# A two-block transformer kernel: the last head pair's query and key panels are split by head in both softmax attentions, and the second head's slabs stand in units 24 and 25, where filler products stood

## The chip, the cores and the metric

The kernel runs on one core of a Trainium2 chip. The metric is the device time of one execution in microseconds, here the median of three runs. The engines are TensorE (PE, matrix products), VectorE (DVE), ScalarE (ACT), GpSimd (POOL) and SyncE (SP, which issues the weight loads). Each runs its own instructions in order and waits for the others by semaphores.

## What is computed

The reference is a model of two blocks on 512 tokens of width 1024, in f32. The first block has a state-space branch, a dilated attention and a gated MLP; the change doesn't touch it. The second block has two layers, each an attention and a convolutional MLP. Their attentions, cut to what matters:

```python
def diff_attention(x, ...):            # 8 heads, two scores maps each
    q, k, v = split(x @ w_qkv)
    logits = einsum(q, k) + bias; masked where the key is later
    p = softmax(logits)
    attn = p[:, 0] - lam * p[:, 1]
    o = rms_norm(einsum(attn, v)) * (1 - lambda_init)
    return o @ w_o

def forgetting_attention(x, ...):      # 16 heads of 64, taken two at a time
    logits = einsum(x @ w_q, k) + decay; masked where the key is later
    p = softmax(logits)
    return einsum(p, v) @ w_o
```

The queries are taken in blocks of 128; a block sees only the keys up to its own end, so its row of scores is 128, 256, 384 or 512 wide.

## The kernel before

**Weights and slabs.** Weights stream from HBM in the order of the list `STREAM`. A panel is 256 output columns wide; it comes in slabs of 256 KB, each of two 128-row chunks (`K1024` is four such slabs). SP loads a slab into one of eight raw slots, POOL splits it into a high and a low part (L603, L605) in one of four slots, and TensorE multiplies: three products for each chunk and half panel (high x high, high x low, low x high). A slab of a q or k panel is 12 products of 512 columns (L655), one of a v panel 24 products of 256 columns (L639). `PAN` and `SLB` give a panel's and a slab's number in the stream; panels alternate between two pairs of PSUM banks, so a panel may start when the panel two before it has been evicted.

**Units.** An attention is cut into 32 units: 8 tiles (a head, or two heads of 64) of four query blocks. Unit u is block u % 4 of tile u // 4; two tiles make a pair, and pair j has its own q, k and v panel. `order2` (L246) writes out by hand one order of steps, which each of TensorE, VectorE and ScalarE walks through and picks its own work from: S(u) scores (TensorE), M(u) bias, row maximum (VectorE) and exponential (ScalarE), D(u) the normaliser and, in the first attention, the difference of the two maps (VectorE), T(u) transposes (TensorE) and their copy to SBUF (ScalarE, in the second attention VectorE too), V(u) the product with v (TensorE), W(u) its eviction. Once in four units Y, Z and X normalise and transpose a finished tile (Y loads another ScalarE table, and the next exponential loads the first one back). O(t) and L(t) write the high and low part of the finished tile t into `opA_hi` and `opA_lo`, which the output projection (`awo`, `bwo`) reads. In a unit u TensorE has T(u), S(u + 2), V(u), and slabs stand before and behind V(u).

**Waits that matter here.** S(u) waits for `sc_ready` of M(u - 1) (the two score banks are one buffer) and, at a pair's first unit, for the evictions of the pair's q and k panels (L966). T(u) waits for D(u) in the first attention and for the exponential of M(u) in the second, where for rows of 384 and 512 the second half of T(u) also waits for W(u - 1). V(u) waits for T(u)'s copy, which on ScalarE stands behind the exponential of M(u + 1). T behind an X waits for ScalarE's copy of X. O waits until the last v slab, which reads `opA_hi`, has been multiplied (L1415).

**Where slabs stand.** During pair j the 12 slabs of pair j + 1 are spread over the eight units: for the last pair two in each of units 16 to 19 (q, then k) and one in each of units 20 to 23 (v). In units 26 to 31 one slab of the first two panels of the output projection stands in each. In units 24 and 25 there is none; T there is preceded by `keep_warm(WARM_UNIT, 2)`, seven products of the mask with the identity (bf16, 512 columns, L758) whose result nobody reads. The eviction of a panel ("epi", `qkv2`) stands on VectorE one unit later, behind D.

Of the kernel before, what the change touches and what calls it, by code (L numbers as in the profile page):

```python
# [11 lines left out]
ALU = mybir.AluOpType  # L12
AX = mybir.AxisListType

P = 128
S = 512
NB = S // P
D = 1024
# [4 lines left out]

WARM_FACTORS, WARM_RESIDUAL, WARM_UNIT = 2, 12, 7
WARM_START = 6
# [57 lines left out]
STREAM += [("gates", 8, K1024), ("ao", 4, K512), ("mix", 4, K1024), ("ffn1", 2 * FP, K1024), ("down1", 4, K2816)]  # L83
STREAM += [((n, j), 1, K1024) for j in range(PAIRS) for n in ("q2", "k2", "v2")]
STREAM += [("awo", 4, K1024), (("fin", 0), 2 * FP, K1024), (("fout", 0), 4, K2816)]
STREAM += [(k, 1, K1024) for k in (("k3", 0), "f", ("v3", 0), ("q3", 0))]
STREAM += [((n, j), 1, K1024) for j in range(1, PAIRS) for n in ("q3", "k3", "v3")]
STREAM += [("bwo", 4, K1024), (("fin", 1), 2 * FP, K1024), (("fout", 1), 4, K2816)]
# [149 lines left out]
def order2(names):  # L238

    project = "awo" if names[0] == "q2" else "bwo"
    out = [("S", 0), ("M", 0), ("D", 0)]  # L246
    late = []
    for j in range(PAIRS):
        fill = [("slab", (n, j + 1), 0, h) for n in names for h in range(4)] if j < PAIRS - 1 else []
        if j == 0:  # L250
            lead, fill = fill[:2], fill[2:]
        for n in range(9 - 2 * (j == 0), len(fill) + 3, 2):
            fill.insert(n, None)
        if j == PAIRS - 1:

            fill = [None] * 2 + [("slab", project, n, k) for k in range(3) for n in range(2)]
        for u in range(8 * j, 8 * j + 8):
            if u < 31:
                out.append(("M", u + 1))

            out += (lead + [("S", 1)]) * (u == 0) + [("W", u - 1)] * (u > 0 and names[0] == "q3") + [("T", u)]
            if u < 30:
                out.append(("S", u + 2))
            out += [("W", u - 1)] * (u > 0 and names[0] != "q3")
            if u % NB == 2 and u > NB and names[0] == "q2":
                out.append(("Z", (u - 5) // NB))
            if u > 24:
                out.append(("L", u - 25))
            if u < 31:
                out.append(("D", u + 1))  # L270
            out += late
            late = []
            done = (u - 5) // NB
            if u % NB == 1 and u > NB and names[0] == "q2":
                out.append(("Y", done))
            for part in ("V", "X"):
                if part == "X" and u % NB == 2 and u > NB and names[0] == "q2":
                    out.append(("X", done))
                if fill and (j < PAIRS - 1 or part == "X"):
                    t = fill.pop(0)  # L280
                    out += [t] * (t is not None)
                    if t is not None and t[1] != project and t[3] == len(K1024) - 1:
                        late = [("epi", t[1], t[2])]
                if part == "V":
                    out += [("X", done)] * (u % NB == 2 and u > NB and names[0] == "q3") + [("V", u)]
            if u in range(24, 31):
                out.append(("O", u - 24))
    return out + [("W", 31)] + [("Y", 7), ("Z", 7)] * (names[0] == "q2") + [("X", 7), ("O", 7), ("L", 7)]
# [4 lines left out]
def build(nc, I, out):  # L293
    ctx = ExitStack()
    with ctx:
# [204 lines left out]
        def source(key, panel, i):  # L500

            name = key if isinstance(key, str) else key[0]
            a = None if isinstance(key, str) else key[1]
            flat = (panel + 2 * i) * PANEL
            twin = panel % 2, (panel // 2 + i) * PANEL
            if name in ("C", "B", "xs", "z"):
# [15 lines left out]
            if name in ("q2", "k2", "v2"):  # L522
                return W["a_w_qkv_2"], 0, ("q2", "k2", "v2").index(name) * D + a * PANEL, PANEL
            if name in ("k3", "v3"):
                return W["w_kvf_2"], 0, ("k3", "v3").index(name) * D + a * PANEL, PANEL
            if name == "q3":
                return W["b_w_q_2"], 0, a * PANEL, PANEL
            if name == "f":
                return W["w_kvf_2"], 0, 2 * D, BH
            return W[{"ao": "w_att_out", "mix": "w_mix_out", "down1": "w_ffn_down", "awo": "a_w_o_2", "bwo": "b_w_o_2",  # L530
                      "fout": f"ffn_w_out_2_{a}"}[name]], 0, flat, PANEL

        def psum_fm(key, panel, m):
# [17 lines left out]
        def _(sp):  # L551
# [3 lines left out]
            def fetch_slab(key, panel, k, i):  # L555
                w, c0, col, n = source(key, panel, i)
                c0, chunks = c0 + sum(SPLIT[key][:k]), SPLIT[key][k]
                s = place(key, panel, k, i)

                wait(sp, slab_split, s + 2 * len(SPLIT[key]) * i - RAW + 1)  # L560
                cols = slice(col, col + n) if isinstance(col, int) else bass.ds(col, n)
                sp.dma_start(raw[s % RAW][:, 0:chunks, 0:n], w[:, c0:c0 + chunks, cols]).then_inc(w_loaded[s % RAW], 16)

# [53 lines left out]
        def _(pe):  # L617
# [11 lines left out]
            def chunk(key, panel, s, c, k, total, gate=None):  # L629
# [12 lines left out]
                if gate is not None:  # L642
# [8 lines left out]
                    return last  # L651
                for m in range(1 if name in ("dt", "f") else 2):
# [305 lines left out]
            def attention(names, fox):  # L958
                u_base = 32 * fox

                def scores(u):
                    tile, qb = u // NB, u % NB
                    j, hh = tile // 2, tile % 2
                    width, q0 = (qb + 1) * P, qb * P
                    if qb == 0 and hh == 0:
                        pe.wait_ge(evicted, 2 * (max(PAN[(names[0], j)], PAN[(names[1], j)]) + 1))  # L966
                    if u == 0:
# [12 lines left out]
                for tok in order2(names):  # L980
# [15 lines left out]
                    elif kind in "TV":  # L996
# [3 lines left out]
                        if kind == "T":  # L1000
                            wait(pe, oT_ready, tiles)
                            if fox and u == 0:
                                pe.wait_ge(c_ready, 1)
                            if u in (24, 25):
                                keep_warm(WARM_UNIT, 2)
                            if fox:
# [70 lines left out]
        def _(act):  # L1077
# [296 lines left out]
            def softmax_units(names, fox):  # L1374
                for tok in order2(names):
# [82 lines left out]
        def _(dve):  # L1458
# [557 lines left out]
            def qkv2(key):  # L2016
                name, j = key
                if name[0] == "v":
                    values_panel(key, v2[j % 2], 0)
                    return  # L2020
                done(key, 0)
                for m in range(2):

                    if name[0] == "q":
                        V.scalar_tensor_tensor(q2[j % 2][:, m, :], psum_fm(key, 0, m), 0.125, rstd_bc[:], ALU.mult, ALU.mult).then_inc(evicted, 1)
                    else:
                        V.tensor_tensor(k2[j % 2][:, m, :], psum_fm(key, 0, m), rstd_bc[:], ALU.mult).then_inc(evicted, 1)

# [159 lines left out]
```

## Time and profile before

| | |
|---|---|
| median of 3 runs | 2502.64 us (2501.11 to 2504.43) |
| profiled execution, its time | 2503.3 us |
| profiled execution, span of its instructions | 2501.5 us |
| TensorE busy | 2456.6 us (98%) |
| VectorE, ScalarE, POOL busy | 1339.2, 751.0, 1612.2 us |
| mean granted TensorE clock | 0.996 of full speed |

The span goes from the first to the last instruction. An engine's busy time is the sum of its instructions; a busy TensorE can still be slowed by a lower clock. Windows give for a stretch its start and end, its length, the busy time and instructions of PE, PEld (weight load), DVE, ACT and POOL, the mean granted TensorE clock (1.00 is full speed), the DMA share and GB/s; the timeline gives each instruction with its start, its duration and what ended the idle time ahead of it. Ends of matmuls are modelled, so that two in a row overlap on paper; what a group of them costs is read from the starts. The first attention of the second block runs from about 1240 to 1432 us, the second from about 1885 to 2092 us.

### The profile page before, as it was taken

To read this page: it belongs to the slowest core of one execution; us is meant where nothing else is said; L and a number is where in the kernel's file an instruction comes from. 1 tells how busy PE (TensorE), PEld (TensorE's weight loads), DVE (VectorE), ACT (ScalarE), POOL (GpSimd) and SP (SyncE) were. 2 spreads that over 40 slices of the span, in tenths; PEclk is the share of its full clock that TensorE was granted. 3 is DMA by queue.
4 is the path that set the end of the run, shared out by engine and by line. 5 is a ranking of instruction groups with operands and counts; after the bars stand their busy time and mean duration, and the time that the engine had idled before them with its cause. 6 is when DMAs were issued, how large, how long until landed. Compare 5 with 4: busy or idle time off the path is not lost.

```text
span 2501.5 us, 38183 instructions
## 1 busy us (share of the span) xinstructions
PE 2456.6 (98%) x13292; PEld 2020.8 (81%) x13292; DVE 1339.2 (54%) x2028; ACT 751.0 (30%) x1397; POOL 1612.2 (64%) x1548
## 2 busy tenths in 40 slices
PE   9999999999999999999999899999999999999998
PEld 7888888888878888888777688888877777888886
DVE  8777675444326333311555559885173334788822
ACT  3564552011232211100344534332042233433300
POOL 8755666755447777776644368887773434788874
PEclk9999999999999999999999999999999999999999
DMA  5433434322223333333322133333222212333331
GB/s 165 127 96 104 114 103 131 97 72 71 69 68 118 93 97 96 97 97 91 114 64 64 43 85 96 96 97 98 85 84 90 72 64 68 89 96 97 97 97 62
DMA packets 235795, 229.28 MB, mean 92 GB/s; under 512 B 15808, under 2 KB 228288, under 8 KB 235672
## 3 DMA queue, kind: packets, MB, share of 16 engines
q1 hardware_dynamic: 212224, 204.72, 28.4%
q10 hardware_dynamic: 23448, 22.84, 3.1%
q8 instruction: 87, 1.43, 0.2%
q14 instruction: 36, 0.29, 0.0%
HBM read 225.29 MB, written 4.84 MB: 92 GB/s over the span
## 4 chain that ended last, share of the span: by engine, by line
PE 90%; DVE 5%; ACT 3%; issue 1%; DMA 0%; POOL 0%; DVEq 0%; ACTq 0%; SPq 0%; POOLq 0%
PE PS L655 53%; PE PS L639 8%; PE PS L646 5%; PE PS L647 5%; PE PS L650 5%; PE PS L730 3%; PE AUX L972 2%; PE AUX L938 1%; PE AUX L919 1%; PE AUX L1016 1%; PE AUX L1028 1%; PE AUX L1033 1%; DVE cacc L1558 1%; PE AUX L876 1%; PE AUX L764 0%
## 5 line engine op out<-in xcount | busy, mean ns | idle before, releaser
L605 POOL TENSOR_TENSOR wlo<-raw,whi 128x512 fp32r<-128x512 f32 x772 | 1059.8, 1373 | 64.4
L603 POOL TENSOR_SCALAR whi<-raw 128x512 fp32r<-128x512 f32 x772 | 554.5, 718 | 798.7 <-issue 438.9
L655 PE MATMUL PS<-opA_hi,whi 128*128 128x512 f32 x1312 | 522.8, 398 | 1.6 <-DVE cu L1549 0.9
L655 PE MATMUL PS<-opA_hi,wlo 128*128 128x512 f32 x1312 | 511.7, 390 | 0.0
L655 PE MATMUL PS<-opA_lo,whi 128*128 128x512 f32 x1312 | 511.1, 390 | 0.0
L655 PEld LDWEIGHTS PS<-opA_hi,whi 128*128 128x128 f32 x1312 | 246.4, 188 | 58.9 <-issue 4.7
L655 PEld LDWEIGHTS PS<-opA_hi,wlo 128*128 128x128 f32 x1312 | 246.2, 188 | 52.8
L655 PEld LDWEIGHTS PS<-opA_lo,whi 128*128 128x128 f32 x1312 | 246.7, 188 | 49.3 <-issue 1.2
L1980 DVE SCALAR_TENSOR_TENSOR facc<-fu,vec,facc 128x512 f32<-128x512 f32 x176 | 216.8, 1290 | 15.8 <-ACT facc L1361 15.8
L646 PE MATMUL PS<-opA_hi,whi 128*128 128x512 f32 x560 | 221.2, 395 | 1.8 <-DVE XT L1847 0.8
L647 PE MATMUL PS<-opA_hi,wlo 128*128 128x512 f32 x560 | 218.6, 390 | 0.0
L639 PE MATMUL PS<-whi,opA_hi 128*128 128x256 f32 x704 | 205.7, 292 | 1.2 <-DVE v L1740 1.2
L639 PE MATMUL PS<-whi,opA_lo 128*128 128x256 f32 x704 | 198.9, 283 | 0.0
L639 PE MATMUL PS<-wlo,opA_hi 128*128 128x256 f32 x704 | 198.9, 283 | 0.0
L655 PE MATMUL PS<-hid_hi,whi 128*128 128x512 f32 x480 | 186.7, 389 | 0.0
L655 PE MATMUL PS<-hid_lo,whi 128*128 128x512 f32 x480 | 186.7, 389 | 0.0
L655 PE MATMUL PS<-hid_hi,wlo 128*128 128x512 f32 x480 | 186.7, 389 | 0.0
L650 PE MATMUL PS<-opA_lo,whi 128*128 128x512 f32 x560 | 172.7, 389 | 0.0
L639 PEld LDWEIGHTS PS<-whi,opA_hi 128*128 128x128 f32 x704 | 134.6, 191 | 8.9 <-issue 4.9
L639 PEld LDWEIGHTS PS<-whi,opA_lo 128*128 128x128 f32 x704 | 134.8, 191 | 1.4 <-issue 1.2
L639 PEld LDWEIGHTS PS<-wlo,opA_hi 128*128 128x128 f32 x704 | 134.6, 191 | 0.0
L1935 DVE COPY branch<-PS 128x512 f32<-128x512 f32 x32 | 21.0, 687 | 204.4 <-PE PS L655 140.4
(320 smaller groups left out, 3826.7 us busy)
## 6 DMA issues: line engine op xcount, KB each, us to landing
raw<-in_w_in_dram SPq DMA_DIRECT2D x184, 256.0 KB, 2.8
raw<-in_ffn_w_in_dram SPq DMA_DIRECT2D x176, 256.0 KB, 2.8
raw<-in_ffn_w_out_dram SPq DMA_DIRECT2D x88, 256.0 KB, 2.7
raw<-in_a_w_qkv_dram SPq DMA_DIRECT2D x48, 256.0 KB, 2.7
raw<-in_w_ffn_gate_dram SPq DMA_DIRECT2D x44, 256.0 KB, 2.8
raw<-in_w_ffn_up_dram SPq DMA_DIRECT2D x44, 256.0 KB, 2.8
raw<-in_w_ffn_down_dram SPq DMA_DIRECT2D x44, 256.0 KB, 2.9
acs_row<-acs_dram ACTq DMA_DIRECT2D x16, 512.0 KB, 5.7
```

The source lines that it names most:

```text
L603: nc.gpsimd.tensor_scalar(whi[slot][:], raw[raw_slot][:], 1.0, 1.0, ALU.mult, ALU.mult).then_inc(w_high, 1)
L605: nc.gpsimd.tensor_tensor(wlo[slot][:], raw[raw_slot][:], whi[slot][:].bitcast(F32), ALU.subtract).then_inc(slab_split, 1)
L639: last = nc.tensor.matmul(psum_tm(key, panel)[:, t, :], a, b[:, c, :], start=t % 2 == 0 and k + n == 0, stop=k == total - 1 and n == 2, sk ...
L646: nc.tensor.matmul(psum_fm(key, panel, m), ah, hi[:, k, :], start=k == 0, stop=False)
L647: nc.tensor.matmul(psum_fm(key, panel, m), al, hi[:, k, :], start=False, stop=False)
L650: last = nc.tensor.matmul(psum_fm(key, panel, m), wh[:, c, m * P:(m + 1) * P], lo[:, k, :], start=False, stop=k == total - 1)
L655: last = nc.tensor.matmul(psum_fm(key, panel, m), a, b[:, k, :], start=k + n == 0, stop=k == total - 1 and n == 2)
L730: last = nc.tensor.matmul(psum_fm(key, panel, m), a, b[:, n0, :], start=n0 + n == 0, stop=n0 == SLAB * nk - 1 and n == 2)
L876: last = nc.tensor.matmul(AUX[q, 2, h * HD:(h + 1) * HD], M[:, u % 2, h, q], xdt[:, u % 2, h * HD:(h + 1) * HD], start=True, stop=True)
L919: nc.tensor.matmul(AUX[:, bank, 0:width], q1[j][:, 2 * gi + hh, q0:q0 + P], k1[j][:, 2 * gi + hh, k0:k0 + width], start=True, stop=False)
L972: last = nc.tensor.matmul(AUX[:, e, 0:width], q2[j % 2][rows, hh, q0:q0 + P], k2[j % 2][rows, hh, 0:width], start=True, stop=True)
L1980: V.scalar_tensor_tensor(facc[:, j, :], fu[:, j, tap:tap + S], col("ffn_conv_w_2", 132 * l + 44 * tap + FT * half + m + 2 * i), facc[:, j, ...
```

## The change

It does the same in both attentions.

- The last pair's q and k panels are split by head: four panels of 128 columns, (q, 3, 0), (k, 3, 0), (q, 3, 1), (k, 3, 1), in place of two of 256. A slab of such a panel (`K_HEAD`) holds four chunks of 128 columns, 256 KB as before; the raw, high and low slots are only seen in another shape (`by_head`). A panel has two slabs of 12 products each and is evicted by one VectorE instruction in place of two, which counts for both.
- The order in the stream becomes q and k of the first head, v, q and k of the second head. In units 16 and 17 stand the two slabs of q and of k of the first head, in 18 and 19 two slabs of v each, in 20 to 23 none, and in units 24 and 25 two slabs of q and of k of the second head, one ahead of V and one behind it.
- The filler products of units 24 and 25 are gone.
- The first unit of the last tile (28) waits for its own q and k panels. Within the last pair an eviction stands at the head of the next unit, ahead of M.
- O(0) and O(1) move from units 24 and 25 to unit 26, behind T, and L(0) and L(1) into unit 26 ahead of D(27); O waits for the last slab of (k, 3, 1).

```diff
-WARM_FACTORS, WARM_RESIDUAL, WARM_UNIT = 2, 12, 7
+WARM_FACTORS, WARM_RESIDUAL = 2, 12
...
+K_HEAD = (2 * SLAB,) * (D // P // (2 * SLAB))
+def last_pair(names):
+    j = PAIRS - 1
+    q, k, v = names
+    return [((q, j, 0), 1, K_HEAD), ((k, j, 0), 1, K_HEAD), ((v, j), 1, K1024), ((q, j, 1), 1, K_HEAD), ((k, j, 1), 1, K_HEAD)]
+def ready_key(name, j, hh):
+    return (name, j, hh) if j == PAIRS - 1 else (name, j)
...
-        fill = [("slab", (n, j + 1), 0, h) for n in names for h in range(4)] if j < PAIRS - 1 else []
+        if j < PAIRS - 2:
+            fill = [("slab", (n, j + 1), 0, h) for n in names for h in range(4)]
+        else:
+            fill = [("slab", k, 0, h) for k, _, c in last_pair(names)[:3] for h in range(len(c))]
...
-            fill = [None] * 2 + [("slab", project, n, k) for k in range(3) for n in range(2)]
+            fill = [("slab", k, 0, h) for k, _, c in last_pair(names)[3:] for h in range(len(c))]
+            fill += [t for k in range(3) for n in range(2) for t in (None, ("slab", project, n, k))]
...
+            if j == PAIRS - 1:
+                out += late
+                late = []
             if u < 31:
                 out.append(("M", u + 1))
...
+            if u == 26:
+                out += [("O", 0), ("O", 1)]
...
-            if u > 24:
-                out.append(("L", u - 25))
+            if u > 25:
+                out += [("L", 0)] * (u == 26) + [("L", u - 25)]
...
-                if fill and (j < PAIRS - 1 or part == "X"):
+                if fill:
...
-            if u in range(24, 31):
+            if u in range(26, 31):
                 out.append(("O", u - 24))
...
-                sp.dma_start(raw[s % RAW][:, 0:chunks, 0:n], w[:, c0:c0 + chunks, cols]).then_inc(w_loaded[s % RAW], 16)
+                slot = by_head(raw[s % RAW]) if n == P else raw[s % RAW][:, 0:chunks, 0:n]
+                sp.dma_start(slot, w[:, c0:c0 + chunks, cols]).then_inc(w_loaded[s % RAW], 16)
...
-                    if qb == 0 and hh == 0:
-                        pe.wait_ge(evicted, 2 * (max(PAN[(names[0], j)], PAN[(names[1], j)]) + 1))
+                    if qb == 0 and (hh == 0 or j == PAIRS - 1):
+                        pe.wait_ge(evicted, 2 * (max(PAN[ready_key(n, j, hh)] for n in names[:2]) + 1))
...
-                            if u in (24, 25):
-                                keep_warm(WARM_UNIT, 2)
...
-                        act.wait_ge(slab_done, slab_end((names[2], PAIRS - 1), 0))
+                        act.wait_ge(slab_done, slab_end((names[1], PAIRS - 1, 1), 0))
...
-                for m in range(2):
-
+                for m in key[2:] or range(2):
+                    ps = psum_fm(key, 0, m if len(key) == 2 else 0)
```

## Rows read from the trace of the kernel before

**Rows 1.** Page of the profile, part 1: busy time and instructions of each engine.
```profile
PE 2456.6 (98%) x13292; PEld 2020.8 (81%) x13292; DVE 1339.2 (54%) x2028; ACT 751.0 (30%) x1397; POOL 1612.2 (64%) x1548
```

**Rows 2.** Windows, units 20 to 23 and 24 to 26, first and second attention.
```profile
1365.65:1387.15 21.50, 20.72 (x155) 17.23 (x153) 12.62 (x40) 10.92 (x32) 9.46 (x10) 1.00 0.19 61
1387.15:1403.05 15.90, 11.44 (x55) 7.78 (x54) 11.62 (x37) 10.40 (x28) 0.00 (x0) 0.89 0.07 18
2023.63:2047.42 23.79, 23.57 (x232) 19.06 (x231) 9.84 (x39) 7.36 (x21) 9.45 (x10) 1.00 0.21 74
2047.42:2062.00 14.58, 13.24 (x102) 8.67 (x101) 7.34 (x28) 6.98 (x19) 0.00 (x0) 0.88 0.06 20
```

**Rows 3.** Windows of the first attention around its lowered clock.
```profile
1394.00:1398.00 4.00, 1.05 (x7) 0.86 (x8) 2.69 (x8) 3.65 (x9) 0.00 (x0) 0.95 0.00 0
1398.00:1402.00 4.00, 4.00 (x17) 3.53 (x17) 2.05 (x9) 1.97 (x6) 0.00 (x0) 0.63 0.02 4
```

**Rows 4.** Chain that ended last, units 18 to 20: start us, us, what.
```profile
1359.20 2.99 PE PS L655 x12
1363.08 2.74 PE PS L655 x12
1366.77 3.06 PE PS L639 x24
```

**Rows 5.** Timeline, TensorE, first attention: start us, us, engine, line, operation, idle before.
```profile
1379.17 0.60 PE L993 MATMUL AUX<-ident,osb 128*128 128x128 f32 x4
1380.54 0.66 PE L1016 MATMUL AUX<-ident,dif 128*128 128x128 f32 x4 [0.78 <-ACT oT L1413]
...
1385.64 1.67 PE L758 MATMUL AUX<-mask,ident_bf 128*128 128x512 bf16 x7
...
1394.03 0.49 PE L972 MATMUL AUX<-k,q 64*128 64x128 f32 x4 [0.61 <-DVE bstat L2054]
1397.44 1.56 PE L1033 MATMUL AUX<-v,pT 128*128 128x128 f32 x6 [2.92 <-ACT pT L1403]
```

**Rows 6.** Timeline, VectorE, first attention: evictions of k and v, then M26 and M27.
```profile
1365.85 1.29 DVE L2027 TENSOR_TENSOR k<-PS,rstd_bc 128x512 f32<-128x512 f32 x2 [1.20 <-PE PS L655]
...
1387.43 1.66 DVE L1740 TENSOR_SCALAR v<-PS,rstd_col 128x256 f32<-128x256 f32 x4
1389.00 0.55 DVE L2054 CUSTOM_DVE_ANT_0 sc<-AUX,tbias 128x384 f32<-128x384 f32 x1
...
1392.67 0.68 DVE L2054 CUSTOM_DVE_ANT_0 sc<-AUX,tbias 128x512 f32<-128x512 f32 x1
```

**Rows 7.** Timeline, ScalarE, first attention: exponentials of M26 and M27 and between.
```profile
1390.28 0.61 ACT L1389 ACTIVATE sc<-sc,bstat 128x384 f32<-128x384 f32 x1 [1.74 <-DVE bstat L2057]
...
1392.16 1.28 ACT L1410 ACT_TABLE_LOAD   x1
...
1393.57 0.61 ACT L1417 ACTIVATE opA_hi<-oT 128x512 fp32r<-128x512 f32 x1
...
1395.49 0.72 ACT L1389 ACTIVATE sc<-sc,bstat 128x512 f32<-128x512 f32 x1
...
1396.92 0.47 ACT L1403 ACTIVATE pT<-AUX 128x384 f32<-128x384 f32 x1
```

**Rows 8.** Timeline, second attention: S23, T23, M27, second half of T26, X5.
```profile
2028.90 1.13 PE L972 MATMUL AUX<-k,q 64*128 64x512 f32 x4
...
2039.75 1.36 PE L1016 MATMUL AUX<-ident,sc 128*128 128x128 f32 x8
...
2052.62 0.69 DVE L2054 CUSTOM_DVE_ANT_0 sc<-AUX,negc 128x512 f32<-128x512 f32 x1 [0.93 <-PE AUX L975]
...
2054.61 0.55 PE L1016 MATMUL AUX<-ident,sc 128*128 128x128 f32 x3 [0.94 <-DVE osb L2081]
...
2056.20 0.98 PE L993 MATMUL AUX<-ident,osb 128*128 128x128 f32 x4 [0.41 <-ACT pT L1403]
```

**Rows 9.** Page of the profile, part 6: loads by line, KB each, median us to landing.
```profile
raw<-in_a_w_qkv_dram SPq DMA_DIRECT2D x48, 256.0 KB, 2.7
```

More of the change, by code:

```diff
@@ L83 @@
 STREAM += [("gates", 8, K1024), ("ao", 4, K512), ("mix", 4, K1024), ("ffn1", 2 * FP, K1024), ("down1", 4, K2816)]
-STREAM += [((n, j), 1, K1024) for j in range(PAIRS) for n in ("q2", "k2", "v2")]
+K_HEAD = (2 * SLAB,) * (D // P // (2 * SLAB))
[5 more added lines that the diff above has]
+    return (name, j, hh) if j == PAIRS - 1 else (name, j)
+STREAM += [((n, j), 1, K1024) for j in range(PAIRS - 1) for n in ("q2", "k2", "v2")] + last_pair(("q2", "k2", "v2"))
 STREAM += [("awo", 4, K1024), (("fin", 0), 2 * FP, K1024), (("fout", 0), 4, K2816)]
 STREAM += [(k, 1, K1024) for k in (("k3", 0), "f", ("v3", 0), ("q3", 0))]
-STREAM += [((n, j), 1, K1024) for j in range(1, PAIRS) for n in ("q3", "k3", "v3")]
+STREAM += [((n, j), 1, K1024) for j in range(1, PAIRS - 1) for n in ("q3", "k3", "v3")] + last_pair(("q3", "k3", "v3"))
 STREAM += [("bwo", 4, K1024), (("fin", 1), 2 * FP, K1024), (("fout", 1), 4, K2816)]
@@ L278, in order2 @@
                     out.append(("X", done))
-                if fill and (j < PAIRS - 1 or part == "X"):
+                if fill:
                     t = fill.pop(0)
                     out += [t] * (t is not None)
-                    if t is not None and t[1] != project and t[3] == len(K1024) - 1:
+                    if t is not None and t[1] != project and t[3] == len(SPLIT[t[1]]) - 1:
                         late = [("epi", t[1], t[2])]
@@ L504, in source @@
             flat = (panel + 2 * i) * PANEL
+            head = key[2] * P if len(key) == 3 and a == PAIRS - 1 else 0
+            width = P if len(key) == 3 and a == PAIRS - 1 else PANEL
             twin = panel % 2, (panel // 2 + i) * PANEL
@@ L522, in source @@
             if name in ("q2", "k2", "v2"):
-                return W["a_w_qkv_2"], 0, ("q2", "k2", "v2").index(name) * D + a * PANEL, PANEL
+                return W["a_w_qkv_2"], 0, ("q2", "k2", "v2").index(name) * D + a * PANEL + head, width
             if name in ("k3", "v3"):
-                return W["w_kvf_2"], 0, ("k3", "v3").index(name) * D + a * PANEL, PANEL
+                return W["w_kvf_2"], 0, ("k3", "v3").index(name) * D + a * PANEL + head, width
             if name == "q3":
-                return W["b_w_q_2"], 0, a * PANEL, PANEL
+                return W["b_w_q_2"], 0, a * PANEL + head, width
             if name == "f":
@@ L531, in source, with by_head @@
                       "fout": f"ffn_w_out_2_{a}"}[name]], 0, flat, PANEL
+        def by_head(slab):
+            return slab[:].rearrange("p c n -> p (c n)").rearrange("p (c n) -> p c n", n=P)
         def psum_fm(key, panel, m):
@@ L651, in chunk @@
                     return last
-                for m in range(1 if name in ("dt", "f") else 2):
+                one_head = SPLIT[key] == K_HEAD
+                if one_head:
+                    wh, wl = by_head(wh), by_head(wl)
+                for m in range(1 if name in ("dt", "f") or one_head else 2):
                     ah, al = wh[:, c, m * P:(m + 1) * P], wl[:, c, m * P:(m + 1) * P]
@@ L2016, in qkv2 @@
             def qkv2(key):
-                name, j = key
+                name, j = key[:2]
                 if name[0] == "v":
@@ L2021, in qkv2 @@
                 done(key, 0)
-                for m in range(2):
+                for m in key[2:] or range(2):
+                    ps = psum_fm(key, 0, m if len(key) == 2 else 0)
                     if name[0] == "q":
-                        V.scalar_tensor_tensor(q2[j % 2][:, m, :], psum_fm(key, 0, m), 0.125, rstd_bc[:], ALU.mult, ALU.mult).then_inc(evicted, 1)
+                        V.scalar_tensor_tensor(q2[j % 2][:, m, :], ps, 0.125, rstd_bc[:], ALU.mult, ALU.mult).then_inc(evicted, len(key) - 1)
                     else:
-                        V.tensor_tensor(k2[j % 2][:, m, :], psum_fm(key, 0, m), rstd_bc[:], ALU.mult).then_inc(evicted, 1)
+                        V.tensor_tensor(k2[j % 2][:, m, :], ps, rstd_bc[:], ALU.mult).then_inc(evicted, len(key) - 1)
             def softmax_units(names, fox):
```

## Prediction

> **What bounds the kernel now.** I read the busy shares first: TensorE is busy 98% of 2501.5 us [rows 1], so a change is worth what it takes out of that queue, less the idle time that it opens there. Next I cut both attentions at the T steps of units 20, 24 and 27 and read the busy time in each stretch [rows 2]. Units 20 to 23 last 21.50 us in the first attention and 23.79 us in the second, and TensorE is idle in 0.78 and 0.22 us of them. Units 24 to 26 last 15.90 and 14.58 us with 4.46 and 1.34 us idle, although 14 filler products stand there, and the granted clock is 0.89 and 0.88. So the softmax chain of VectorE and ScalarE is covered where a weight slab stands in each unit and shows where none does. The clock's two rows name what goes before a fall: TensorE has 1.05 us of work in four, then the mean clock of the next four is 0.63, that is mostly the 1.2 GHz level [rows 3]. What that costs is the missing share: 0.11 of 15.90 and 0.12 of 14.58, 1.75 us in each attention.
>
> **What is removed.** Two calls of seven filler products. One call holds TensorE 1.51 us (1385.64 to the transpose at 1387.15, where the stretch of rows 2 ends) [rows 2, 5], so 3.0 us in each attention and 6.0 in all. They lie on TensorE's own path. With full cover of the softmax chain the change would give just that.
>
> **What is moved.** A q or k slab costs 2.99 and 2.74 us, 2.87 on the mean, a v slab 3.06 [rows 4]; the 24 slabs of the two last pairs stay 24, with as many products of 512 columns. Split by head, four q and k slabs leave units 17 to 23 and stand in 24 and 25, the four v slabs come forward into 18 and 19, two in each. As v slabs take the place of k slabs there, these two units grow by 4 x 0.12 = 0.5 us (0.4 in the second attention). Units 20 to 23 are left with **no slab at all**, where each had one. SP's loads and POOL's splits follow the slabs' order; present units 18 and 19 hold two slabs each at the durations of rows 4 with no wait for a split, so these queues keep pace in 24 and 25 too, and I cost them at nothing (the price without that cover is the last rival). What the slabs covered must be worked out step by step.
>
> **Units 20 to 23, first attention.** T20 starts at 0. VectorE takes the v epilogue at 0.2 (the k epilogue now starts 0.2 behind its T20) [rows 2, 6] and needs 1.57 us for it (1387.43 to M26 at 1389.00), so M22 starts at 1.8. From one M to the next there are 3.67 us (1389.00 to 1392.67): the exponentials of M22 and D22 lie between [rows 6]. M23 starts at 5.4, and S24 can follow 1.36 later, at 6.8 (1392.67 to 1394.03) [rows 5, 6]. ScalarE starts M22's exponentials 1.28 behind M22, at 3.05, and reaches Y4's table load 1.88 later, at 4.9 [rows 6, 7]. From that load to M23's exponentials there are 3.33 us with one copy of L1417, 0.63 to the next start, which the change takes out of here: 2.7, so 7.6. The exponentials take 1.43 to T22's copy, and V22 follows 0.52 behind that: 9.6 [rows 5, 7]. V22 takes 0.7 (half of 1.56 at the lower clock), X4 to T23 1.37 (1379.17 to 1380.54) [rows 5], and T23 to T24 takes the present 5.10 less its slab of 3.0, 2.1, and 0.1 for T23's copy, which now waits for the exponentials: T24 at 13.9. Against 21.50 this is **-7.6 us**, where 12.2 of v slabs and 1.5 of a filler call leave: 6.1 come back as idle time.
>
> **The same, second attention.** M22 at 1.75, S23 at 2.8, its 1.13 us and a hand-over put M23 at 4.2 [rows 6, 8]. The second half of T22 waits for W21 behind M23: 1.99 us (2052.62 to 2054.61), 6.2. X4 comes 3.58 us after M23 (2052.62 to 2056.20), 7.8 [rows 8]. T23 follows 1.4 later as above, and T24 3.2 after T23 (2039.75 to 2047.42, less 1.5 of fillers and 3.0 of slab) [rows 2, 8]: 12.4. Against 23.79: **-11.4 us**. 12.2 and 1.5 leave here too, and 2.3 come back; without a table load the gaps are shorter.
>
> **Units 24 to 26.** S26 starts at 0.25, the slabs of q at 1.1, and V24 lies between: end at 7.0. Then the **new wait**: VectorE has the q epilogue in front of M26, and it can't start before the slab ends. It starts 0.2 later and takes half of 1.29 [rows 6], M26 starts at 7.8, and S27, 384 columns wide, comes 1.1 later (1.36 for 512) at 8.9. TensorE has only T25 meanwhile and waits 1.6 us. The two slabs of k end at 16.0 and the wait comes again: M27 at 16.85, S28 at 18.2. V26 needs M27's exponentials and a copy behind them, 1.28 and 0.26 for the wider rows, 1.43 and 0.52: 20.3. V26, X5 and a slab of the projection end at 24.1, where T27 starts. O0 and O1 move behind T26's copy and L0 and L1 behind them; with 0.61 us for a copy [rows 7] O1 ends at 21.3 and L1 at 22.1, while the slab's second chunk wants them at 22.7. D27 stands behind L1 on VectorE and ends at 23.3, 0.8 before T27. These are hidden; were X5 0.8 us earlier, they would show. The same in the second attention: M26 at 8.3, S27 9.4, k ends 16.9, M27 17.7, second half of T26 19.7, X5 21.3, T27 at 25.6. Against the present stretches: 24.1 - 15.90 = **+8.2** and 25.6 - 14.58 = **+11.0**, with the changed kernel at the full clock and the present one with its 1.75 us.
>
> **The clock in the changed kernel.** Between 16.4 and 20.3 (first) and 17.3 and 21.3 (second) TensorE has one score step to do, as little as in the stretch before the fall [rows 3]. I take one fall in each, 1.7 us. Units 20 to 23 of the first attention have a like gap: from 5.1 to 9.6 two short steps. For a fall there the bounds are 0 and 1.7; I take 1.2, since X4's wait (0.78 us now) [rows 5] lies within. In the second attention the longest gap there is 1 us, so I take none; a fall would cost 1.0.
> The Trainium skill speaks against this change here: "TensorE: Matmul & The Clock Gate", section "What's actually happening", has the throttled state as the default, which activity releases. The trace agrees with it as far as rows 3 go; no run here shows yet what half-filled units do. By that rule each new wait could bring a fall, and it stands as the rival below.
>
> **Sum.** First: 0.5 - 7.6 + 8.2 + 1.7 + 1.2 = +4.0. Second: 0.4 - 11.4 + 11.0 + 1.7 + 0 = +1.7. Together +5.7 us. The profiled execution took 2503.3 us, 1.8 over its span and 0.7 over the median 2502.64; 2503.3 + 5.7 - 0.7 = 2508.3. My steps are read to 0.1 us and some twenty of them are chained, so each attention may be off by 1.0.
>
> **Rivals.**
> *The clock stays up.* The waits come as worked out and no gap lowers the clock: 1.1 and 0.0, so +1.1 and 2503.7. For it: the present units 24 and 25 with idle of 0.9 and 0.6 pass at full clock. Against it: rows 3.
> *More falls.* The 1.6 and 1.4 us waits ahead of S27 and units 20 to 23 of the second attention bring three falls more, 1.7 + 1.7 + 1.0 = 4.4: 2512.7. This is what the skill's rule named above would make of it.
> *The gaps of units 20 to 23 close* (the other side). Place: the transposes and products of these units. If the chain ran ahead while units 16 to 19 are dense, so that VectorE's M and ScalarE's exponentials are done a unit earlier, the idle time of 6.1 and 2.3 us and the fall of 1.2 go: 5.7 - 9.6 = -3.9, or 2498.7. It decides from 5.7 us: if the two stretches are together shorter than 26.3 (13.9 + 12.4) by that, the change is no loss. Against it: S of unit u+2 can't start before M of u+1, so the chain never leads by over two units. Only with still shorter waits at S27 and S28 does it pass 0.2%.
> *It doesn't do what it says.* The split panels arrive in runs of 128 columns, 512 bytes, where they are 1024 now, and could come late. A slab of 256 KB lands in 2.7 us now [rows 9]; twice that is 5.4, but eight slots are fetched ahead and units 20 to 23 use none. Bounds 0 and, for the first slab of four panels waiting those 2.7 us, 10.8: 2519. I take 0.
>
> **How the numbers follow.** A measurement of this kernel tells about 0.2%, 5.0 us, from no change. Forecast 0.45 (2506 to 2511, with 0.12 of it under 2507.6); clock stays up 0.20 (no change); more falls 0.20 (slower); gaps close 0.10, half of it faster; late weights 0.05, of which 0.04 slower. Faster 0.05, same 0.12 + 0.20 + 0.05 + 0.01 = 0.38, slower 0.33 + 0.20 + 0.04 = 0.57. The range takes in the clock that stays up and the further falls: 2502 to 2513.5.
>
> **What would show it.** In the changed trace: T20 to T24 of 13.9 to 15 and some 12.4 us, TensorE idle there by 5 to 7 and 2 to 4 us, V22 waiting for ScalarE's copy; S27 and S28 waiting for VectorE, 1.4 to 1.8 us each; T24 to T27 near 25.8 and 27.3 us; two or three stretches of lower clock in the place of two; all else, the 1365 us before and everything from T27 on, shifted only. It is wrong if units 20 to 23 show little idle time, if M26 doesn't wait for the q epilogue, or if the clock holds.

## The result and the profile after

The changed kernel takes 2512.63 us (median of 5 runs, 2511.11 to 2515.73) against 2502.64: ratio 1.004, interval 1.0029 to 1.0051. It is slower by 10.0 us where 5.7 were forecast. The direction and the place were right, the size was not.

The profiled execution took 2515.5 us, with a span of 2513.7. First the page's busy shares of the changed kernel, which answer to [rows 1]:

```profile
PE 2462.4 (98%) x13264; PEld 2023.5 (81%) x13264; DVE 1338.5 (53%) x2028; ACT 751.1 (30%) x1397; POOL 1613.8 (64%) x1548
```

28 matmuls fewer, the filler products, and yet 5.8 us *more* busy time on TensorE, with a mean granted clock of 0.991 where it was 0.996. That sum is one of this execution: a second profile of the changed kernel, further down, has 2455.1 us. What stays from profile to profile is seen in windows of the changed kernel. They are cut at the T steps of units 16, 20, 24 and 27, first attention, then second (columns as in [rows 2]):

```profile
1337.59:1367.61 30.02, 30.02 (x196) 25.49 (x195) 16.28 (x48) 11.17 (x32) 15.17 (x16) 1.00 0.22 63
1367.61:1384.65 17.04, 11.18 (x53) 7.46 (x51) 10.40 (x38) 10.46 (x31) 1.88 (x2) 0.76 0.12 31
1384.65:1411.43 26.78, 21.81 (x96) 15.96 (x96) 12.29 (x38) 10.96 (x30) 7.60 (x8) 0.90 0.13 39
1999.84:2032.76 32.92, 32.92 (x276) 27.28 (x273) 10.96 (x43) 7.36 (x21) 14.50 (x15) 1.00 0.25 79
2032.76:2045.57 12.81, 10.74 (x131) 6.79 (x129) 8.79 (x35) 6.03 (x18) 1.89 (x2) 1.00 0.22 68
2045.57:2072.28 26.71, 22.98 (x145) 16.66 (x143) 8.71 (x31) 8.07 (x23) 7.60 (x8) 0.94 0.12 40
```

The kernel before has 29.56, 21.50, 15.90 and 32.46, 23.79, 14.58 us there (the second, third, fifth and sixth are [rows 2]). The first attention goes from 66.96 to 73.84 us, the second from 70.83 to 72.44: together +8.5. The worst row is the second: the clock is 0.76 over units 20 to 23, and TensorE has work in 11.18 of 17.04 us. Two windows of the changed kernel isolate the lowered stretch, ahead of it and in it:

```profile
1371.00:1376.40 5.40, 2.33 (x15) 1.16 (x11) 3.48 (x11) 5.34 (x13) 0.00 (x0) 0.99 0.19 51
1376.40:1386.60 10.20, 8.52 (x32) 5.73 (x32) 5.05 (x21) 5.22 (x20) 0.00 (x0) 0.50 0.00 1
```

TensorE had 2.33 us of work in 5.4, then stood at 1.2 GHz for 10.2 us, far longer than the fall of [rows 3], and on into unit 24, which starts at 1384.65. The timeline of TensorE in the changed kernel (start us, us, line, operation, idle ahead of it) gives the waits, first in units 20 to 23 of the first attention, then in units 25 to 27:

```profile
1370.47 1.13 PE L1006 MATMUL AUX<-k,q 64*128 64x512 f32 x4 [1.11 <-DVE bstat L2086]
1372.29 0.71 PE L1065 MATMUL AUX<-v,pT 128*128 128x128 f32 x4 [0.68 <-ACT pT L1435]
...
1374.49 0.49 PE L1006 MATMUL AUX<-k,q 64*128 64x128 f32 x4 [0.70 <-DVE bstat L2086]
1377.30 1.65 PE L1065 MATMUL AUX<-v,pT 128*128 128x128 f32 x6 [2.32 <-ACT pT L1435]
1378.74 1.06 PE L1027 MATMUL AUX<-ident,osb 128*128 128x128 f32 x4
1380.58 1.11 PE L1048 MATMUL AUX<-ident,dif 128*128 128x128 f32 x4 [0.78 <-ACT oT L1445]
```

```profile
1394.40 1.13 PE L1006 MATMUL AUX<-k,q 64*128 64x512 f32 x4 [1.59 <-DVE bstat L2086]
...
1403.82 0.49 PE L1006 MATMUL AUX<-k,q 64*128 64x128 f32 x4 [1.84 <-DVE bstat L2086]
1405.86 0.94 PE L1065 MATMUL AUX<-v,pT 128*128 128x128 f32 x6 [1.54 <-ACT pT L1435]
```

These are the waits that were forecast: V22 for ScalarE's copy, S27 and S28 for VectorE. The last one answers to the 2.92 us of [rows 5]. VectorE's timeline shows why S27 waits: the eviction of q stands ahead of M26 and can't start before the slab ends.

```profile
1392.70 0.69 DVE L2057 SCALAR_TENSOR_TENSOR q<-PS,rstd_bc 128x512 f32<-128x512 f32 x1 [6.49 <-PE PS L689]
1393.31 0.55 DVE L2086 CUSTOM_DVE_ANT_0 sc<-AUX,tbias 128x384 f32<-128x384 f32 x1
```

VectorE idles 6.49 us with M26 ready to run behind that eviction.

### The profile page after: what moved, and what is told of

Read it like the earlier page. It is cut to its first block, busy times and chain, and to the rows that moved or that the text cites. A ratio compares the mean times of both kernels' runs of the same rounds, so it can differ in the third digit from the quotient of the medians.

```text
span 2513.7 us, 38145 instructions
## 1 busy us (share of the span) xinstructions
PE 2462.4 (98%) x13264; PEld 2023.5 (81%) x13264; DVE 1338.5 (53%) x2028; ACT 751.1 (30%) x1397; POOL 1613.8 (64%) x1548
## 4 chain that ended last, share of the span: by engine, by line
PE 90%; DVE 5%; ACT 3%; issue 1%; DMA 0%; DVEq 0%; ACTq 0%
PE PS L689 53%; PE PS L670 8%; PE PS L677 5%; PE PS L678 5%; PE PS L681 5%; PE PS L764 3%; PE AUX L1006 2%; PE AUX L972 1%; PE AUX L953 1%; PE AUX L1060 1%; PE AUX L1048 1%; PE AUX L1065 1%; DVE cacc L1590 1%; PE AUX L910 1%; PE AUX L962 0%
```

## The experiments

Theory: two new holes in the cover, each with a fall of the clock. Units 20 to 23 have no slab (A), and in units 24 and 25 the eviction stands ahead of M (B). Rivals: the split panels themselves cost time (short DMA runs, more hand-overs); or the filler products were needed where they stood. Each experiment's time is compared with the kernel before on the same chip (2502.46 us for the first four, 2501.84 for the next three). The table has the six stretches of each profiled execution, read like the windows above, their sum against the 137.79 us of before, and the difference of the medians.

| | 16-20 | 20-24 | 24-27 | 16-20 | 20-24 | 24-27 | sum | stretches | median |
|---|---|---|---|---|---|---|---|---|---|
| before | 29.56 | 21.50 | 15.90 | 32.46 | 23.79 | 14.58 | 137.79 | | |
| after | 30.02 | 17.04 | 26.78 | 32.92 | 12.81 | 26.71 | 146.28 | +8.5 | +10.0 |
| e1_spread | 19.57 | 19.99 | 27.00 | 21.89 | 22.31 | 26.83 | 137.59 | -0.2 | +1.6 |
| e2_m_first | 30.02 | 17.03 | 20.81 | 32.93 | 12.80 | 22.19 | 135.78 | -2.0 | +2.6 |
| e3_both | 19.58 | 19.98 | 20.50 | 21.89 | 22.31 | 22.23 | 126.49 | -11.3 | -11.0 |
| e4_gaps_filled | 30.02 | 14.17 | 25.91 | 32.92 | 12.81 | 27.26 | 143.09 | +5.3 | +7.2 |
| e5_no_fillers | 29.56 | 19.98 | 17.66 | 32.47 | 22.26 | 12.81 | 134.74 | -3.1 | -0.5 |
| e6_split_only | 29.57 | 21.49 | 15.68 | 32.47 | 23.77 | 13.05 | 136.03 | -1.8 | +1.5 |
| e7_all_filled | 30.02 | 14.17 | 24.34 | 32.92 | 12.80 | 25.71 | 139.96 | +2.2 | +5.8 |

**Hole A closed: one slab in each of units 16 to 23.** From the changed kernel:

```diff
+        if j == PAIRS - 2:
+            fill = [t for slab in fill for t in (slab, None)]
-        for n in range(9 - 2 * (j == 0), len(fill) + 3, 2):
+        for n in range(9 - 2 * (j == 0), len(fill) + 3 if j < PAIRS - 2 else 0, 2):
...
-            if j == PAIRS - 1:
+            if u > 24:
                 out += late
                 late = []
```

> The changed kernel with one part altered: the eight slabs of the last pair that were packed two to a unit into units 16 to 19 stand one to a unit in 16 to 23, and v is evicted behind D25 again as in the kernel before. Theory of the empty units: the waits of units 20 to 23 (5.9 us in the first attention, 2.0 us in the second) and the lower clock there (0.76 over 17.04 us, 4 us) go, some waits of 0.8 us at the copy of X stay; the units 24 to 26 keep their waits. About 12 us less than the changed kernel, near 2501, T20 to T24 near 20 and 22 us at a clock of 1.00. Rival, the waits in front of S27, S28 and V26 are the loss: T20 to T24 longer by the slabs, waits elsewhere, 2509 to 2513. Rival, the split panels are the loss (their slabs or loads cost more): 2512 as before.

Measured 2504.10 us, ratio 1.0006, interval 0.9997 to 1.0015. Units 16 to 23 and the start of 24 run at full clock; of the 8.4 us gained on the changed kernel, 7.5 lie in the first attention's units 16 to 24 (47.06 to 39.56). S27, S28 and V26 wait 1.59, 1.84 and 1.54 us, to the hundredth as in the changed kernel: hole B doesn't depend on A. The median missed the forecast by some 3 us. The profile can't say why, since the profiled execution, at 2501.31 us the shortest of its eleven, met it. Windows ahead of V26 and around it show something else:

```profile
1386.40:1395.00 8.60, 6.35 (x34) 4.99 (x32) 3.95 (x12) 4.12 (x9) 3.79 (x4) 1.00 0.17 55
1395.00:1402.00 7.00, 5.87 (x19) 5.09 (x20) 4.89 (x16) 4.38 (x14) 0.00 (x0) 0.51 0.13 40
```

The fall in unit 26 lasts 7 us here, where that of the kernel before lies within some 4 [rows 3], although the same steps follow the gap: V26, X5 and a slab. So the length of a fall isn't set by the steps behind it alone.

**Hole B closed: M ahead of the eviction.** From the changed kernel:

```diff
-            if j == PAIRS - 1:
-                out += late
-                late = []
             if u < 31:
                 out.append(("M", u + 1))
+            if u > 24:
+                out += late
+                late = []
```

> The changed kernel with one part altered: in units 25 and 26 VectorE does M26 and M27 ahead of the evictions of q and k, where the changed kernel has them behind. Theory of the new waits: S27's 1.6 and 1.4 us go, S28's 1.8 and the second half of T26's 2.4 us shrink to some 0.4 (one eviction behind the slab), V26 and X5 no longer wait for the exponentials of M27 (1.5 and some 0.3 us), and no clock falls in unit 26: about 7 us of waits and 2 to 3 us of clock less, near 2502 to 2504, with units 20 to 23 as long as in the changed kernel. Rival, only the empty units 20 to 23 matter and TensorE would wait in 24 to 26 for something else: 2511 to 2513.

Measured 2505.09 us, ratio 1.0009, interval 1.0 to 1.0018, 1 us beyond the forecast's end. VectorE's timeline in this run: M26 now starts 1.49 us behind T24 (1384.70) where it was 8.66, and the eviction of q follows the slab as before.

```profile
1386.19 0.55 DVE L2086 CUSTOM_DVE_ANT_0 sc<-AUX,tbias 128x384 f32<-128x384 f32 x1
...
1392.15 0.69 DVE L2057 SCALAR_TENSOR_TENSOR q<-PS,rstd_bc 128x512 f32<-128x512 f32 x1 [4.72 <-PE PS L689]
```

S27 and V26 wait for nothing, S28 waits 0.53 us for the eviction of k that it needs itself, and no fall is left in units 24 to 26 (20.81 and 22.19 us, clock 0.99 and 1.00, the 0.99 being the end of A's lowered stretch). Hole A is unchanged: 17.03 us.

**Both closed.** The two edits together.

> The alterations of the two kernels above together: slabs one to a unit in 16 to 23, and M26 and M27 ahead of the evictions of q and k. If the empty units and the order of the evictions are two separate losses, their gains add: 12 and 9 us less than the changed kernel, near 2491 to 2494, below the kernel before. If both only move one loss on (the chain of VectorE and ScalarE being the bound through units 16 to 27), the sum is smaller: 2498 to 2502.

Measured **2491.45 us** (2489.87 to 2491.61), ratio 0.9953, interval 0.994 to 0.9967: 11 us under the kernel before and 21 under the changed one. Windows of this run, T16 to T20, T24 and T27, first and second attention:

```profile
1335.95:1355.53 19.58, 18.80 (x101) 14.08 (x99) 13.16 (x43) 10.92 (x32) 7.60 (x9) 1.00 0.18 55
1355.53:1375.51 19.98, 19.20 (x148) 16.54 (x147) 12.48 (x39) 10.92 (x32) 7.56 (x9) 1.00 0.16 53
1375.51:1396.01 20.50, 19.41 (x96) 14.59 (x95) 13.75 (x39) 10.35 (x25) 8.98 (x10) 1.00 0.19 64
1983.77:2005.66 21.89, 21.68 (x180) 15.44 (x177) 9.72 (x39) 7.35 (x21) 7.54 (x9) 1.00 0.22 73
2005.66:2027.97 22.31, 22.09 (x227) 18.36 (x225) 8.35 (x35) 7.36 (x21) 7.55 (x9) 1.00 0.22 72
2027.97:2050.20 22.23, 21.32 (x146) 15.59 (x143) 9.75 (x35) 7.33 (x19) 8.75 (x9) 1.00 0.19 60
```

The clock is full in all six, and TensorE's idle time in them is 4.0 us, where the kernel before has 6.8. Of the 11.3 us, 2.8 are that idle time; the other 8.5 are busy time: the 28 filler products (4 calls of 1.51 us, 6.0) and, as I read the rest, the low clock of the two units 26. In the stretches the edits nearly add (8.7 and 10.5 us off the changed kernel alone, 19.8 together); in the medians they give 8.4 and 7.4 alone and 21.0 together. Why the medians don't add is not settled. What lies outside the six stretches differs as well: 2361.9, 2367.5 and 2363.2 us in the profiles of these three runs, 2367.4 in that of the changed kernel, and it is part of every median.

**Is it the clock or the wait? Unread products in the gaps of units 20 to 23, first attention.** Nothing else changes; the waits stand.

```diff
+                gaps = {("S", 23): 5, ("V", 21): 3, ("T", 22): 1, ("S", 24): 3, ("V", 22): 10, ("T", 23): 3}
+                unread = 2 * (PAN[(names[1], PAIRS - 1, 0)] % 2) + 1
                 for tok in order2(names):
                     kind, u = tok[0], tok[1]
+                    for _ in range(0 if fox else gaps.get((kind, u), 0)):
+                        nc.tensor.matmul(PS[:, unread, :], ident_bf[:], mask1[:, 0:S], start=True, stop=True)
```

> The changed kernel with products that nobody reads put into the waits of units 20 to 23 of the first attention alone: 5 ahead of S23, 3 of V21, 1 of T22, 3 of S24, 10 of V22 and 3 of T23, of 0.216 us each, about as long as those waits. It takes the clock apart from the waits. If the slow T20 to T24 (17.0 us against 13.9 worked out at the full clock) is the clock: 14 to 14.5 us at a clock of 1.00, and about 3 us less than the changed kernel, near 2509.5. If it is the chain of VectorE and ScalarE: 17 us as before and 2512.5, or more where a product delays a step.

Measured 2509.65 us, ratio 1.0027, interval 1.0016 to 1.0038. The window T20 to T24 of this run:

```profile
1366.42:1380.59 14.17, 13.74 (x76) 7.23 (x76) 10.06 (x38) 9.70 (x28) 1.88 (x2) 1.00 0.11 36
```

```profile
1376.11 0.94 PE L1069 MATMUL AUX<-v,pT 128*128 128x128 f32 x6
```

With 25 products *more* the stretch is 2.87 us shorter and the clock full. V22, the line below the window, starts 9.69 us behind T20 in both kernels; everything saved comes behind it. So the chain is 14.17 us long and the low clock costs 2.87.

**Were the fillers on the path? The kernel before with none in units 24 and 25.**

```diff
-WARM_FACTORS, WARM_RESIDUAL, WARM_UNIT = 2, 12, 7
+WARM_FACTORS, WARM_RESIDUAL, WARM_UNIT = 2, 12, 0
```

> The kernel before without its two calls of seven filler products in each attention; nothing of the computation is left out. My prediction put these products on TensorE's own path, 1.51 us a call, 6.0 us in all; by that the kernel gets 6 us faster, 2496.5 us, and units 24 to 26 last 13 to 14 us in place of 15.90 in the first attention. The rival: the eviction of v, M26, M27 and the exponentials behind them set the end of these units in the kernel before, and none of them waits for a filler product. Then the products stood in time that the chain needs anyway: 2502.5, units 24 to 26 stay near 15.9 us and TensorE's idle time there grows by what the products took; with one more lowered stretch of the clock in each attention it is 2504 to 2506.

Measured 2501.36 us, ratio 0.9996, interval 0.9987 to 1.0005. In the first attention T20 to T27 takes 37.64 us where it took 37.40. T24 comes 1.52 us earlier, and unit 24 gives it back. VectorE and TensorE in this run:

```profile
1388.63 1.66 DVE L1740 TENSOR_SCALAR v<-PS,rstd_col 128x256 f32<-128x256 f32 x4
1390.20 0.55 DVE L2054 CUSTOM_DVE_ANT_0 sc<-AUX,tbias 128x384 f32<-128x384 f32 x1
```

```profile
1390.38 0.46 PE L1033 MATMUL AUX<-v,pT 128*128 128x128 f32 x2 [2.43 <-DVE v L1740]
...
1398.63 1.65 PE L1033 MATMUL AUX<-v,pT 128*128 128x128 f32 x6 [2.93 <-ACT pT L1403]
```

The low clock of unit 26 lasts longer than with the fillers [rows 3]:

```profile
1395.80:1402.60 6.80, 3.97 (x14) 3.63 (x15) 3.56 (x12) 4.49 (x12) 0.00 (x0) 0.50 0.00 0
```

Even so M26 starts 23.35 us behind T20 (1366.85), V26 31.78; in the kernel before it is 23.35 and 31.79 [rows 2, 5, 6]. The eviction of v, M26, M27 and V26 set these units, and no filler product is in that chain. In the second attention T20 to T27 falls from 38.37 to 35.07 us, 1.5 in front of T24, the rest with the lowered clock of unit 26, which this profile doesn't show there. The rival holds for the first attention, the prediction's step for half of the second.

**Does the split itself cost? All slabs where the kernel before has them.** The changed kernel with the stream's order q, q, k, k, v and the `order2`, filler products and O of the kernel before:

```diff
-    return [((q, j, 0), 1, K_HEAD), ((k, j, 0), 1, K_HEAD), ((v, j), 1, K1024), ((q, j, 1), 1, K_HEAD), ((k, j, 1), 1, K_HEAD)]
+    return [((q, j, 0), 1, K_HEAD), ((q, j, 1), 1, K_HEAD), ((k, j, 0), 1, K_HEAD), ((k, j, 1), 1, K_HEAD), ((v, j), 1, K1024)]
...
```

> The split by head alone: four panels of 128 columns in the stream's order q, q, k, k, v, their slabs at the positions of the kernel before (two in each of units 16 to 19, one in each of 20 to 23), with the filler products in units 24 and 25, and evictions, O and L where they stood. If only the place of the slabs matters, the split costs nothing: 2502.5, within 1.5 us of the kernel before, and no slab of L689 waits for a split. Rival: panels that arrive in runs of 512 bytes, or twice as many bank hand-overs between TensorE and VectorE, cost time: 2505 us or more, with idle time ahead of the first slab of a panel.

Measured 2503.29 us, ratio 1.0004, interval 0.9995 to 1.0013. T16 to T20 is 29.57 and 32.47 us against 29.56 and 32.46, T20 to T24 21.49 and 23.77 against 21.50 and 23.79. In its place the split costs nothing that these stretches show. From T27 of the second attention to the end this profile takes 441.56 us, where the three of the kernel before have 439.51 or 439.52, with a clock of 0.91 between 2118 and 2136 us that is 1.00 there. The split alone doesn't force that: the run with one slab to a unit and the one with both holes closed hold it too and have 439.52 and 439.51.

**All gaps filled: the case "the clock stays up".** The run with the filled gaps, with more products in units 24 to 26 and in the second attention:

```diff
-                gaps = {("S", 23): 5, ("V", 21): 3, ("T", 22): 1, ("S", 24): 3, ("V", 22): 10, ("T", 23): 3}
+                gaps = {("S", 27): 7, ("S", 28): 8, ("V", 26): 7}
+                if not fox:
+                    gaps.update({("S", 23): 5, ("V", 21): 3, ("T", 22): 1, ("S", 24): 3, ("V", 22): 10, ("T", 23): 3})
+                else:
+                    gaps = {("S", 27): 6, ("T2", 26): 10}
...
```

(`T2` is the place ahead of the second half of T.)

> The changed kernel with products that nobody reads in every wait of the last two tiles: those of the run that filled units 20 to 23 of the first attention, and more ahead of S27 (7), S28 (8) and V26 (7) there and of S27 (6) and the second half of T26 (10) in the second attention. It measures the case that the prediction called 'the clock stays up'. Theory: the waits stay as long as they are, the clock's falls go, 1.7 us for each of the two units 26 beside the 3.0 already seen: 2506 us, or 2503.7 by the prediction's own sum for that case; T24 to T27 of 24.1 and 25.6 us. Rival: the lowered clock is not what makes these units long, and the products only delay the steps behind them: 2509.6 or above.

Measured 2507.66 us, ratio 1.0023, interval 1.0013 to 1.0033: between the 2506 of the theory and the 2509.6 of its rival. Windows of this run, T20 to T24 and T27, first and second attention:

```profile
1365.55:1379.72 14.17, 13.79 (x77) 7.22 (x76) 10.05 (x38) 9.70 (x28) 1.89 (x2) 1.00 0.11 34
1379.72:1404.06 24.34, 24.15 (x119) 16.59 (x118) 11.28 (x36) 10.98 (x30) 7.60 (x8) 1.00 0.14 44
2023.12:2035.92 12.80, 10.74 (x130) 6.79 (x128) 8.78 (x35) 6.02 (x18) 1.89 (x2) 1.00 0.22 70
2035.92:2061.63 25.71, 25.02 (x161) 17.14 (x159) 8.65 (x31) 7.95 (x23) 7.60 (x8) 1.00 0.14 42
```

Full clock everywhere, and the lengths are those of the prediction's chain: 13.9, 24.1, 12.4 and 25.6 us. TensorE waits for the same steps as long as ever, now with unread products in the gaps. So the forecast's waits were right; of the +8.5 us of the stretches 6.3 go with the clock, and +2.2 stay. The median, however, says +5.8 where these stretches say +2.2.

**Are the falls of the clock in every execution?** The kernels before (twice), after and with all gaps filled, each profiled once more.

> The kernel before, unchanged, profiled a second time. My sum took both lowered stretches of unit 26 (1.75 us in each attention) as a fixed part of the kernel before. If that is right, they stand here again: T24 to T27 of 15.9 and 14.6 us. The rival: a fall there comes in some executions only, as those in other stretches of the program seem to; then one or both are missing, T24 to T27 is 14.2 to 15.7 and about 13.0 us, and the changed kernel loses up to 3.4 us more against it than one pair of profiles says.

> The kernel before a third time, with the same two expectations: fixed falls give 15.9 and 14.6 us again, falls by chance a mixture.

> The changed kernel, unchanged, profiled a second time. If the half-filled units 20 to 23 of the first attention always bring the lowered clock, T20 to T24 is 17.0 us again, and the falls of unit 26 stand again (26.8 and 26.7 us). If they come by chance, T20 to T24 lies between 14.2 and 17.

> The kernel with products in every wait of the last tiles, profiled a second time, since its first profile was the shortest of its executions and its median lay 2.9 us above. If these attentions are sound, T20 to T24 and T24 to T27 are again 14.2, 24.3, 12.8 and 25.7 us with no lowered clock there, and what the median has more stands as lowered stretches elsewhere. The rival: the falls of units 20 to 26 come back in other executions in spite of the products.

Measured in single profiled executions 2504.78, 2504.94, 2510.92 and 2506.50 us. Windows T20 to T24 and T27, first and second attention; first the kernel before (second profile), then the changed kernel:

```profile
1367.20:1388.70 21.50, 20.72 (x155) 17.23 (x153) 12.63 (x40) 10.92 (x32) 9.49 (x10) 1.00 0.20 61
1388.70:1404.57 15.87, 11.42 (x54) 7.82 (x53) 11.61 (x37) 10.40 (x28) 0.00 (x0) 0.89 0.05 17
2025.16:2048.93 23.77, 23.56 (x232) 19.05 (x231) 9.84 (x39) 7.36 (x21) 9.47 (x10) 1.00 0.22 73
2048.93:2063.48 14.55, 13.21 (x103) 8.69 (x101) 7.33 (x28) 6.98 (x19) 0.00 (x0) 0.88 0.06 20
```

```profile
1366.33:1383.37 17.04, 11.18 (x52) 7.47 (x51) 10.39 (x38) 10.46 (x31) 1.88 (x2) 0.72 0.09 28
1383.37:1409.65 26.28, 21.31 (x95) 16.10 (x95) 12.29 (x38) 10.96 (x30) 7.59 (x8) 0.92 0.13 40
2028.70:2041.50 12.80, 10.74 (x131) 6.78 (x129) 8.78 (x35) 6.03 (x18) 1.89 (x2) 1.00 0.22 73
2041.50:2068.70 27.20, 23.05 (x145) 16.84 (x143) 8.65 (x31) 7.95 (x23) 7.60 (x8) 0.94 0.13 39
```

The third profile of the kernel before has 21.49, 15.87, 23.77 and 14.53 us, the kernel with all gaps filled 14.18, 24.31, 12.80 and 25.74. So the falls at these places come in each of two or three profiles of a kernel, and the rival, that they come by chance, doesn't hold there, with one exception: the split-only run, whose order is that of the kernel before, lacks the fall of the second attention's unit 26 (13.05 us in place of 14.6). At other places falls do come in some executions only. A window early in the program, in the first and the second profile of the kernel before:

```profile
163.00:167.00 4.00, 3.28 (x28) 3.31 (x29) 4.00 (x7) 3.58 (x7) 0.10 (x1) 1.00 0.22 71
```

```profile
163.00:167.00 4.00, 3.30 (x17) 3.33 (x18) 4.00 (x7) 3.19 (x6) 0.09 (x1) 0.57 0.21 69
```

That is code which no kernel here changes.

## Why the prediction was right in direction and short in size

Point by point, with the stretches of both profiles of the changed kernel (the second in brackets):

- **Units 16 to 19**, forecast +0.5 and +0.4: measured +0.46 and +0.46. Right, but partly by luck: the 0.12 us a slab behind it doesn't come out of [rows 4], where 3.06 less 2.87 is 0.19, 0.8 in all.
- **Units 20 to 23, first attention**, the chain 13.9 us: 14.17 at full clock in the run with filled gaps. S24 and V22 start 6.88 and 9.69 us behind T20, where 6.8 and 9.6 were worked out. Right.
- **The clock in these units**, forecast 1.2 us within bounds of 0 and 1.7: this is the step that failed. It costs 2.87 us there (17.04 less 14.17), and runs on for 2 us behind T24. I took the price of the fall of [rows 3] as the upper bound. But there a slab follows V26 and X5; here more sparse units follow the gap, and the 1.2 GHz level stands for 10.2 us in one piece in place of 4. That the sparse work keeps the clock low is my reading. No run tests it alone, and it isn't the whole: behind the gap of unit 26, with the same steps as in the kernel before, the level stood for some 7 us in two runs (one slab to a unit; no fillers).
- **Units 24 to 26**, forecast 24.1 and 25.6 us at full clock: 24.34 and 25.71 with all gaps filled. S27 waits 1.59 us (forecast 1.6). Right.
- **One fall in each unit 26**, forecast 1.7: 26.78 (26.28) and 26.71 (27.20) less the lengths at full clock give 2.4 (1.9) and 1.0 (1.5). In the first attention the end of the lowered stretch of units 20 to 23 is in that figure; the run that fills only those has 25.91, so the fall of unit 26 itself costs 1.6.
- **Second attention, 20 to 23**, forecast 12.4 and no fall: 12.81 (12.80), full clock. Right within 0.4.
- **The sum**: forecast +4.0 and +1.7, measured +6.9 (+6.4) and +1.6 (+2.1), 8.5 in each profile. The 2.8 us that were missing, by the first profile: +1.7 for the clock in units 20 to 23 (2.87 less 1.2), +0.9 for the end of that lowered stretch in unit 24 (26.78 less 25.91), +1.0 for four chains that were read 0.1 to 0.4 short, -0.8 for the two falls of unit 26, which cost 1.6 and 1.0 in place of 1.7 each. The median's +10.0 has 1.5 more, inside its interval (7.3 to 12.8); single executions have falls elsewhere, so I put it on none.
- **The filler products "lie on TensorE's own path"**, 6.0 us: wrong for the first attention, where taking them away moves T27 by +0.24 us, and half right for the second. The sum didn't rest on it, since it set whole stretches against each other; the sentence on full cover, which promised that gain, did.
- **SP, POOL and the loads at nothing**: right. In the changed kernel TensorE has no idle time ahead of a slab in units 24 and 25 of either attention.
- **Rivals.** "More falls" came nearest with 2512.7, but that is luck, since its places were others: neither S27's wait nor the second attention's units 20 to 23 lowered the clock; the excess lies in the stretch that I had priced, at 2.87 us where my bound was 1.7. The rule of the Trainium skill, "TensorE: Matmul & The Clock Gate", section "What's actually happening" (throttled by default, activity releases it), agrees with the trace in the first attention: 11.18 us of work in 17.04 went with a clock of 0.76. In the second attention half-filled units brought no fall: 10.74 in 12.81 went with 1.00. "The clock stays up" could be made by hand, and its stretches give +2.2 against the forecast +1.1. "Late weights" and "the gaps close" didn't happen.

**Open.** With all gaps filled the stretches give +2.2, and two profiled executions of that kernel average 1.3 us over three of the kernel before (2505.6 and 2504.3); its median says +5.8, interval 3.3 to 8.3. The profiles show how far the rest of the program can differ: outside the six stretches (the span less their sum) the kernel before takes 2363.7, 2365.3 and 2365.5 us, the changed kernel 2367.4 and 2362.8, this one 2363.0 and 2364.8. So the first profile of the changed kernel has +3.7 there against the first of the kernel before, its second -2.5 against the mean of the other two, and "all else shifted only" holds within that. One such place is the start of the second attention, here in the first and the second profile of the changed kernel:

```profile
1876.00:1895.00 19.00, 16.92 (x83) 11.85 (x81) 8.52 (x25) 2.52 (x10) 9.55 (x10) 0.91 0.47 141
```

```profile
1876.00:1895.00 19.00, 16.25 (x86) 11.92 (x85) 8.24 (x26) 3.11 (x11) 8.49 (x9) 1.00 0.43 132
```

Whether the unprofiled executions lose their time in the same way, no run here shows. Medians stand 1.5 to 4.6 us above the stretches in every row of the table but one, so I read single steps from the stretches and verdicts from the medians.

## What to carry to other kernels

Work that is moved into one hole should not leave another: the same 24 slabs, with one in each of units 16 to 23 and the softmax step ahead of the eviction, gave 11 us, where two in some units, none in others and the eviction first lost 10. Neither alteration by itself did better than the kernel before. An eviction that waits for the end of a matmul group belongs behind the softmax step of the same unit on its engine, not ahead of it. The price of one fall of the clock is no upper bound: where more gaps followed, the low level stood for 10.2 us, where a slab followed, for 4 to 7.

## What the runs showed of the hardware

- The 1.2 GHz level stood for 10.2 us in one piece with TensorE busy in 8.52 of them; with 25 products that nobody reads in the gaps of these units the clock stayed at 2.4 GHz and the stretch was 2.87 us shorter.
- Filler products cost next to nothing where a chain of two other engines sets the time: without 14 of them in the first attention, 3.0 us of TensorE, T27 came 0.24 us later.
- Weight panels of 128 columns, in runs of 512 bytes, cost no more than 256 in these units: T16 to T24 of the first attention 51.06 us in the split-only run, 51.06 before.
